# Attention's weighted sums in half-row matmul pairs, in units of 128 queries

### What is the reference?

```python
def diff_attention(q, k, v, lam):
    ...
    k1 = k[..., :QK_DIM]          # QK_DIM = 64
    k2 = k[..., QK_DIM:]
    def block(qblk):
        s1 = jnp.einsum('bqhd,bkhd->bhqk', qblk[..., :QK_DIM], k1).astype(jnp.float32) * scale
        s2 = jnp.einsum('bqhd,bkhd->bhqk', qblk[..., QK_DIM:], k2).astype(jnp.float32) * scale
        a = jax.nn.softmax(s1, axis=-1) - lam * jax.nn.softmax(s2, axis=-1)
        return jnp.einsum('bhqk,bkhv->bqhv', a.astype(v.dtype), v)   # V_DIM = 128
```

### What does the change do?

The weighted sums of a step are split by rows: keys 0 to 63 of a tile go to one bank of pO, keys 64 to 127 to the other, as pairs of 64-row matmuls. VectorE copies one bank and adds the other to it. A unit of 256 queries is now worked off as two halves of 128 queries, each with four key tiles a step (9 steps a half, 18 a unit as before); a prompt unit takes two steps instead of one, so there are 1184 steps instead of 1168. The gate projections are put into the steps in 2 parts of 4 matmuls instead of 8 parts of one, the convolution in 2 parts instead of 8.

```diff
--- before.py
+++ after.py
@@ -649,12 +649,18 @@
         n += 18
         if i % 4 == 3:
             p = i // 4
-            out.append((1, p % 4, TS + (p // 4) * TP, 1, p, n))
-            n += 1
+            out.append((1, p % 4, TS + (p // 4) * TP, 2, p, n))
+            n += 2
     return out
 
 
-NSTEP = 64 * 18 + 16
+NSTEP = 64 * 18 + 16 * 2
+
+
+def p2_part(u, s):
+
+    kind, _, _, ns, _, _ = p2_units()[u]
+    return s // (ns // 2), s % (ns // 2), 2 if kind else 4
 
 
 def p2_owner():
@@ -662,7 +668,7 @@
     return [(u, s) for u, (_, _, _, ns, _, _) in enumerate(p2_units()) for s in range(ns)]
 
 
-SIDE_PARTS = {"gate": (8, 0.216), "conv": (8, 0.30), "outT": (1, 0.20), "row": (2, 0.9), "col": (2, 1.3), "ckT": (2, 0.25)}
+SIDE_PARTS = {"gate": (2, 0.95), "conv": (2, 1.1), "outT": (1, 0.20), "row": (2, 0.9), "col": (2, 1.3), "ckT": (2, 0.25)}
 
 
 def p2_side():
@@ -946,14 +952,15 @@
             if kind == 1 and h == 0:
                 j = (q0 - TS) // TP
                 T.wait_ge(k.ld_kvp[j % 2], 48 * (j // 2 + 1))
-        if n == 16:
+        if n == 8:
             T.wait_ge(k.ckT_evac, 2)
         if n >= 2:
             T.wait_ge(k.exp_done, n - 1)
-        for t in range(2):
+        sub, ss, nt = p2_part(u, s)
+        for t in range(nt):
             for a in range(2):
-                last = T.matmul(b.pS[n % 2][:, a, t * QB:(t + 1) * QB], lhsT=keys(u, 2 * s + t)[a * 64:(a + 1) * 64, :],
-                                rhs=b.qTt[u % 4][a * 64:(a + 1) * 64, :], start=True, stop=True)
+                last = T.matmul(b.pS[n % 2][:, a, t * 128:(t + 1) * 128], lhsT=keys(u, nt * ss + t)[a * 64:(a + 1) * 64, :],
+                                rhs=b.qTt[u % 4][a * 64:(a + 1) * 64, sub * 128:(sub + 1) * 128], start=True, stop=True)
         last.then_inc(k.s_mm, 1)
 
     def weighted(n):
@@ -965,17 +972,16 @@
             T.wait_ge(k.vones, 5)
             T.wait_ge(k.ld_cv, 16 * NCT)
         T.wait_ge(k.exp_done, n + 1)
-        for a in range(2):
-            if s == 0 and u >= 1:
-                T.wait_ge(k.o_evac, 2 * (u - 1) + a + 1)
-            for t in range(2):
-                for qc in range(2):
-                    last = T.matmul(b.pO[:, a, qc * VW:qc * VW + 129],
-                                    lhsT=b.PT[n % 4][:, a * 512 + t * QB + qc * 128:a * 512 + t * QB + (qc + 1) * 128],
-                                    rhs=values(u, 2 * s + t), start=(s == 0 and t == 0 and qc == 0),
-                                    stop=(s == ns - 1 and t == 1), skip_group_check=True)
-            if a == 0 and s == ns - 1:
-                last.then_inc(k.av_half, 1)
+        sub, ss, nt = p2_part(u, s)
+        if ss == 0 and 2 * u + sub >= 1:
+            T.wait_ge(k.o_evac, 2 * (2 * u + sub))
+        for t in range(nt):
+            for a in range(2):
+                for r in range(2):
+                    last = T.matmul(b.pO[:, r, a * VW:a * VW + 129],
+                                    lhsT=b.PT[n % 4][64 * r:64 * r + 64, a * 512 + t * 128:a * 512 + (t + 1) * 128],
+                                    rhs=values(u, nt * ss + t)[64 * r:64 * r + 64, :], start=(ss == 0 and t == 0 and a == 0),
+                                    stop=(ss == ns // 2 - 1 and t == nt - 1), skip_group_check=True)
         last.then_inc(k.av_mm, 1)
 
     def side_part(m, p):
@@ -989,7 +995,8 @@
                 T.wait_ge(k.ld_h[g % 2], 16 * (g // 2 + 1))
             if p == 0 and g == 0 and j % 4 == 0:
                 T.wait_ge(k.ld_w[j // 4], 32)
-            last = T.matmul(px[:], lhsT=b.wg[:, p, j * 128:(j + 1) * 128], rhs=b.hTw[g % 2][:, p, :], start=(p == 0), stop=(p == 7))
+            for kk in range(4 * p, 4 * p + 4):
+                last = T.matmul(px[:], lhsT=b.wg[:, kk, j * 128:(j + 1) * 128], rhs=b.hTw[g % 2][:, kk, :], start=(kk == 0), stop=(kk == 7))
         elif kind == "conv":
             x = 4 * g + j
             if p == 0:
@@ -997,11 +1004,12 @@
             if x == 0 and p == 0:
                 T.wait_ge(k.wc_done, 2)
             segs = p2_conv_segments(g)
-            for o0, w0, nt, t0 in segs:
-                for jj in range(4):
-                    last = T.matmul(px[32 * jj:32 * jj + 32, o0:o0 + nt], lhsT=b.Wc[:, p, 4 * j + jj, :],
-                                    rhs=b.xc[x % 2][:, jj, w0 + 4 * p:w0 + 4 * p + nt], start=(p == 0 and o0 == 0), stop=(p == 7),
-                                    tile_position=(0, 32 * jj), skip_group_check=True)
+            for q in range(4 * p, 4 * p + 4):
+                for o0, w0, nt, t0 in segs:
+                    for jj in range(4):
+                        last = T.matmul(px[32 * jj:32 * jj + 32, o0:o0 + nt], lhsT=b.Wc[:, q, 4 * j + jj, :],
+                                        rhs=b.xc[x % 2][:, jj, w0 + 4 * q:w0 + 4 * q + nt], start=(q == 0 and o0 == 0), stop=(q == 7),
+                                        tile_position=(0, 32 * jj), skip_group_check=True)
         elif kind == "outT":
             T.wait_ge(k.onb_done, g + 1)
             pv = px[:].bitcast(BF16)
@@ -1059,11 +1067,17 @@
 
 def p2_scalar(nc, k):
     S, b = nc.scalar, k.p2
+    units, owner = p2_units(), p2_owner()
     for n in range(NSTEP):
         S.wait_ge(k.s_mm, n + 1)
         if n >= 4:
             S.wait_ge(k.av_mm, n - 3)
-        S.activation(out=b.PT[n % 4][:], in_=b.pS[n % 2][:].rearrange("p a q -> p (a q)"), func=AF.Exp, scale=0.125).then_inc(k.exp_done, 1)
+        u, st = owner[n]
+        if units[u][0] == 0:
+            S.activation(out=b.PT[n % 4][:], in_=b.pS[n % 2][:].rearrange("p a q -> p (a q)"), func=AF.Exp, scale=0.125).then_inc(k.exp_done, 1)
+        else:
+            S.activation(out=b.PT[n % 4][:].rearrange("p (a q) -> p a q", a=2)[:, :, 0:256], in_=b.pS[n % 2][:, :, 0:256],
+                         func=AF.Exp, scale=0.125).then_inc(k.exp_done, 1)
     phase_end(S, k, 2)
 
 
@@ -1074,20 +1088,22 @@
     convs = [m for m, w in enumerate(side) if w[0] == "conv"]
     outs = [m for m, w in enumerate(side) if w[0] == "outT"]
 
-    def take(u):
-        oc = b.ocp[u % 3]
-        if u >= 3:
+    def take(u, sub):
+        oc, v = b.ocp[u % 3], 2 * u + sub
+        kind, h, q0, ns, i, n0 = units[u]
+        if u >= 3 and sub == 0:
             V.wait_ge(k.o_step, 6 * (u - 3) + 3)
-        V.wait_ge(k.av_half, u + 1)
-        V.tensor_copy(out=oc[:, 0:2, 0:129], in_=b.pO[:, 0, 0:2 * VW].rearrange("p (a w) -> p a w", w=VW)[:, :, 0:129]).then_inc(k.o_evac, 1)
-        V.wait_ge(k.av_mm, units[u][5] + units[u][3])
-        V.tensor_copy(out=oc[:, 2:4, 0:129], in_=b.pO[:, 1, 0:2 * VW].rearrange("p (a w) -> p a w", w=VW)[:, :, 0:129]).then_inc(k.o_evac, 1)
+        V.wait_ge(k.av_mm, n0 + (sub + 1) * (ns // 2))
+        V.tensor_copy(out=oc[:, sub:4:2, 0:129], in_=b.pO[:, 0, 0:2 * VW].rearrange("p (a w) -> p a w", w=VW)[:, :, 0:129]).then_inc(k.o_evac, 1)
+        V.wait_ge(k.o_evac, 2 * v + 1)
+        V.tensor_tensor(out=oc[:, sub:4:2, 0:129], in0=oc[:, sub:4:2, 0:129], in1=b.pO[:, 1, 0:2 * VW].rearrange("p (a w) -> p a w", w=VW)[:, :, 0:129],
+                        op=ALU.add).then_inc(k.o_evac, 1)
 
     def combine(u):
         oc, sm, oa, ob = b.ocp[u % 3], b.sm[u % 2], b.oa[u % 2], b.ob[u % 2]
         if u >= 2:
             V.wait_ge(k.onb_done, u - 1)
-        V.wait_ge(k.o_evac, 2 * u + 2)
+        V.wait_ge(k.o_evac, 4 * u + 4)
         V.reciprocal(out=sm[:, 0:4], in_=oc[:, 0:4, 128]).then_inc(k.o_step, 1)
         V.wait_ge(k.o_step, 6 * u + 1)
         V.tensor_scalar(out=sm[:, 4:6], in0=sm[:, 2:4], scalar1=c.lamc[:, 1:2], scalar2=None, op0=ALU.mult).then_inc(k.o_step, 1)
...
@@ -1162,6 +1178,7 @@
 
     mods = [m for m, w in enumerate(side) if w[0] in ("row", "col")]
     ends = {n0 + ns - 1: u for u, (_, _, _, ns, _, n0) in enumerate(units)}
+    halves = {n0 + (j + 1) * (ns // 2) - 1: (u, j) for u, (_, _, _, ns, _, n0) in enumerate(units) for j in range(2)}
     mod_at = {}
     for x in range(8):
         n0 = side[mods[x]][3][0] - 90
@@ -1177,8 +1194,8 @@
     V.tensor_tensor(out=b.Wc[:].rearrange("p q j m -> p (q j) m"), in0=b.mask[:].unsqueeze(1).broadcast_to([128, 128, 32]),
                     in1=c.colsW[:].unsqueeze(2).broadcast_to([128, 128, 32]), op=ALU.mult).then_inc(k.wc_done, 1)
     for n in range(NSTEP + 16):
-        if n in ends:
-            take(ends[n])
+        if n in halves:
+            take(*halves[n])
         for m, w in enumerate(side):
             if w[0] == "row" and w[3][0] == n:
                 take_row(m)
...
```

More of the change, by code:

```diff
@@ L1884, in alloc_sems @@
     k.side_mm, k.macc_done, k.ld_wr, k.ld_brow = sem("side_mm"), sem("macc_done"), sem("ld_wr"), sem("ld_brow")
-    k.ckT_evac, k.exp_done, k.o_evac, k.av_half = sem("ckT_evac"), sem("exp_done"), sem("o_evac"), sem("av_half")
+    k.ckT_evac, k.exp_done, k.o_evac = sem("ckT_evac"), sem("exp_done"), sem("o_evac")
     k.wc_done, k.onb_done, k.row_half, k.row_mm = sem("wc_done"), sem("onb_done"), sem("row_half"), sem("row_mm")
```

### Where does the old version spend its time?

One profiled execution on the slowest core, in us unless ns is written; L12 is line 12 of the kernel. 1 busy time (PEld: TensorE's weight loads), 2 busy tenths in 40 slices (PEclk: granted clock), 3 DMA queues, 4 the chain that ended last, 5 costly groups with the idle time before them and its releaser, 6 DMA issues.

```text
span 3760.8 us, 77316 instructions; the slowest of 8 cores (3738.4 to 3760.8 us)
## 1 busy us (share of the span) xinstructions
PE 3421.6 (91%) x26912; PEld 1754.3 (47%) x26912; DVE 1765.7 (47%) x3100; ACT 2253.0 (60%) x3177; POOL 879.7 (23%) x954
## 2 busy tenths in 40 slices
PE   7999959999999999999995778829999999999898
PEld 6555435555555555555552333304444444444344
DVE  1555212333333334334332566607766677665665
ACT  1666547777787777877784454315555554553543
POOL 1000000100000001000001667613333333333233
PEclk9999979999999999999997889959999999999899
DMA  8555493644353444433105476650111111111111
GB/s 188 147 150 144 146 192 64 78 94 83 92 103 62 109 96 65 99 89 64 50 30 123 149 224 204 210 201 29 51 62 62 55 47 46 62 57 46 36 57 40
DMA packets 303618, 367.21 MB, mean 98 GB/s; under 512 B 90910, under 2 KB 240250, under 8 KB 302474
## 3 DMA queue, kind: packets, MB, share of 16 engines
q1 hardware_dynamic: 240026, 318.21, 28.4%
q0 software_dynamic: 63216, 44.04, 9.4%
HBM read 279.69 MB, written 131.78 MB: 109 GB/s over the span
## 4 chain that ended last, share of the span: by engine, by line
PE 62%; POOL 9%; ACT 8%; issue 7%; DVE 6%; DMA 5%; SPq 1%; POOLq 0%; DVEq 0%; ACTq 0%
PE pO L973 17%; PE pS L955 10%; PE pD L1684 9%; PE pX L992 8%; POOL actT L1642 6%; PE pa L55 3%; PE pb L55 3%; PE pX L1002 3%; ACT ta L1776 2%; ACT ta L1755 2%; PE pq L55 2%; PE pk L55 2%; PE pv L55 2%; DMA xh<-x_scr 2%; DVE ta L1838 1%
## 5 line engine op out<-in xcount | busy, mean ns | idle before, releaser
L1066 ACT ACTIVATE PT<-pS 128x1024 bf16<-128x1024 f32 x1168 | 1185.5, 1025 | 347.1 <-PE pS L955 323.5
L973 PE MATMUL pO<-Vh,PT 128*128 128x129 bf16 x8192 | 650.1, 222 | 0.5
L973 PEld LDWEIGHTS pO<-Vh,PT 128*128 128x128 bf16 x8192 | 470.7, 98 | 219.0 <-issue 217.8
L992 PE MATMUL pX<-hTw,wg 128*128 128x512 bf16 x1280 | 410.1, 379 | 17.2 <-DVE gt L1133 12.5
L955 PE MATMUL pS<-qTt,kTh 64*128 64x256 bf16 x4096 | 403.0, 275 | 11.7 <-DMA qTt<-qT_scr 10.6
L1684 PE MATMUL pD<-wdn,actT 128*128 128x512 bf16 (+2 forms) x1804 | 400.4, 380 | 3.9 <-POOL actT L1642 3.9
L1642 POOL TENSOR_TENSOR actT<-ta,tb 128x510 bf16<-128x510 f32 (+2 forms) x242 | 284.0, 1173 | 482.1 <-ACT ta L1755 400.4
L1838 DVE SCALAR_TENSOR_TENSOR ta<-pa,colsC,ta 128x510 f32<-128x510 f32 (+2 forms) x484 | 339.0, 701 | 107.2 <-ACT ta L1776 80.5
L1776 ACT ACTIVATE ta<-pa,colsC 128x510 f32<-128x510 f32 (+2 forms) x242 | 157.0, 649 | 376.4 <-POOL actT L1642 302.8
L1838 DVE SCALAR_TENSOR_TENSOR tb<-pb,colsC,tb 128x510 f32<-128x510 f32 (+2 forms) x484 | 337.6, 698 | 29.0 <-ACT tb L1776 1.8
L797 POOL TENSOR_SCALAR sm<-sm 128x2 f32<-128x2 f32 x80 | 21.4, 267 | 1390.8 <-DVE sm L1102 1161.3
(11 more groups left out here) (182 smaller groups left out, 4323.9 us busy)
## 6 DMA issues: line engine op xcount, KB each, us to landing
xt<-xs SPq DMA_DIRECT2D x40, 512.0 KB, 6.2
g_scr<-gt SPq DMA_DIRECT2D x160, 128.0 KB, 1.7
gr<-g_scr SPq DMA_DIRECT2D x80, 256.0 KB, 7.2
x3t<-xs SPq DMA_DIRECT2D x40, 512.0 KB, 5.9
x_scr<-x1t SPq DMA_DIRECT2D x40, 512.0 KB, 3.8
xh<-x_scr SPq DMA_DIRECT2D x39, 512.0 KB
xc<-gluT_scr SPq DMA_DIRECT2D x128, 135.0 KB, 3.3
wr<-w_ada SPq DMA_DIRECT2D x8, 2048.0 KB, 13.4
```

Of the source, the lines that this page charges most:

```text
L973: last = T.matmul(b.pO[:, a, qc * VW:qc * VW + 129], lhsT=b.PT[n % 4][:, a * 512 + t * QB + qc * 128:a * 512 + t * QB + (qc + 1) * 128], r ...
L992: last = T.matmul(px[:], lhsT=b.wg[:, p, j * 128:(j + 1) * 128], rhs=b.hTw[g % 2][:, p, :], start=(p == 0), stop=(p == 7))
L1066: S.activation(out=b.PT[n % 4][:], in_=b.pS[n % 2][:].rearrange("p a q -> p (a q)"), func=AF.Exp, scale=0.125).then_inc(k.exp_done, 1)
```

### How long did it take before?

| what | value |
|---|---|
| time, median of 3 runs (lowest, highest) | 3998.52 us (3762.42, 4104.71) |
| the profiled execution: time, span of its slowest core | 3762.42 us, 3760.8 us |
| spans of the 8 cores | 3738.4 to 3760.8 us |
| mean granted TensorE clock, die 0, die 1 | 0.959, 0.958 |
| TensorE matmul busy, whole span | 3421.6 us, 91% |
| ScalarE busy, whole span | 2253.0 us, 60% |
| VectorE busy, whole span | 1765.7 us, 47% |
| TensorE, ScalarE, VectorE busy in 1400 to 1800 us | 393.6, 318.3, 150.1 of 400 us |
| granted clock in 1400 to 1800 us | 1.00 |

### What did the forecast say?

The prediction took TensorE's time per step to bound the attention stage, until ScalarE's exp, some 1240 us, becomes the floor. It summed 3762 - 175 (shape changes) + 10 (added steps) + 65 (handover), about 3662 us, range 3585 to 3790.

### What happened to the run time?

Change in run time: +1.8%.

The changed kernel takes 3823.06 to 3840.39 us where the kernel before takes about 3762 us: the ratio is 1.018, with a 95% interval of 1.015 to 1.021. It is slower by 1.8%, where 3662 us was forecast.

A forecast was written before the change was run, and what follows sets the result against it.

The forecast's parts named there:

- net removal 175 us: Attention stage: half-row weighted sums share the scores' array shape, leaving shape changes only around side chunks; about 175 us saved.
- 10 us for added steps: Attention stage: sixteen more steps cost 10 us.
- Pairs of 129 columns overlap: Weighted sums in the attention stage: half-row matmul pairs run together as the scores do, so streamed columns stay the same.
- loads and matmuls issue fast enough: TensorE in attention: eight 256-column convolution matmuls in 0.33 us, shape change included, show issue keeps up; no cost charged.
- The handover of the accumulator: Half-unit ends in attention: copy, add and handoffs, less scores, cost 0.8 us at 160 ends, 130 us; 65 us charged.
- The hiding: Half-unit ends in attention: near half of the 130 us hides in steps where ScalarE has become the limit.
- Only TensorE's time counts until ScalarE's 1240 us become the floor.: Attention stage: TensorE sets the pace of each step until ScalarE's exp, some 1240 us in all, becomes the floor.
- The rival in the prediction: Weighted sums: weight loads for 129-column pairs do not overlap, adding 500 us, near 4160 us; slower by over 2% given 0.18.

### Why was the prediction wrong?

The main cause of the measured outcome: the half-row matmuls did take about 150 us of work from TensorE, and waits that the kernel did not have before took 234 us: 112 us for the accumulator to be copied and added, 90 us for ScalarE's exp, 32 us in which TensorE stood in the middle of a series of matmuls that wait for nothing, because its instructions came late. The stage grew by 55 us.

Step by step.

- *Scores and sums in one array shape save a change of shape of 0.105 us each; net removal 175 us, less 10 us for added steps.* Right in kind and nearly in size. The sums went from 0.56 to 0.46 us a step and the scores from 0.33 to 0.22 wherever no side work stands between. By the traces TensorE's own work fell by 153 us; with full rows put back on otherwise equal terms (no add) the difference was 143 us. The Trainium skill, "TensorEngine Tiling (Array Packing)", section "Key Properties", says that changing the tiling mode drains TensorE. The traces agree that a change has a price, 0.10 to 0.11 us each.
- *Pairs of 129 columns overlap, and loads and matmuls issue fast enough.* The first half held: 16 half-row matmuls take 0.46 us. The second held within a step, and failed over the stage. It was read from a stretch of eight matmuls. With 40928 instead of 26912 matmuls in the program, 9 to 16 times a core TensorE had nothing to do for 1.3 to 7.4 us, mostly shortly after GpSimd had issued weight conversions, and 90 of 97 such holds ended 1.2 to 1.6 us after an instruction packet had landed. With the conversions moved behind the loop, the holds fell from 32 to 10 us and the stage by 31 us. No term of the sum stood for this.
- *The handover of the accumulator costs 0.8 us at 160 ends, near 130 us, of which near half hides where ScalarE is the limit; charge 65.* The gross size was near: 115 us (its own terms, 2 x 0.43 + 0.2 - 0.2, give 0.86 us an end and 138 us, not 130). The hiding was the error. A wait for the accumulator and a wait for exp fall in different steps: the ends come every nine steps, the exp is short of time in the steps without side work. With the add alone left out, the waits for the accumulator fell by 57 us and the time by about 45. In the kernel before, these waits were 3 us in all, with the same two banks: each bank held one softmax's sums, the first bank's copy was released before the second bank's last sums, and each bank's next sums waited for its own copy alone. Half rows put every sum into both banks up to the last matmul, and the next sums wait for the copy and the add.
- *Only TensorE's time counts until ScalarE's 1240 us become the floor.* This is the step that failed most: the sum had nothing for it. The stage stayed far above 1240 us, and still TensorE lost 90 us to exp. A floor on the whole stage is not what binds. Scores lie in two buffers, so TensorE can be two steps ahead and no more: a step without side work now takes 0.68 us against 1.02 for an exp, and what TensorE gains there it stands and waits for; the step with a gate part takes 1.65 us, and the lead gained before is too short to feed ScalarE through it, which idles 387 us in 600 to 2000 us. With full rows a light step takes 0.89 us and that wait is 3 us. That it is the two buffers that make the difference is argued from these numbers; no run changed their number. And the 90 us are not to be had alone: with a shorter exp only 14 us of the stage came back.

Put right, the sum is 3762 - 153 + 112 + 90 + 32 - 26 = 3817 us; measured were 3823 to 3840. The 26 are waits at the side banks that went away with the coarser side parts. Against the forecast of 3662 us that is 47 us more for the handover, 90 for exp, 32 for late instructions and 12 for less work taken away (153 us, not 165), less the 26: 155 us. The waits are means over the cores, while the time is that of the slowest, where TensorE stood 48 us for instructions and not 32.

The rival in the prediction, pairs that do not overlap and 4160 us, did not come. That limits stack is shown by two runs: with the exp shortened by a fifth alone (to three quarters of the scores), the waits for exp fell by 58 us and the stage by 14, as the time in which TensorE stood for instructions rose by 25 us and the waits for the accumulator by 5; with the add left out, the exp shortened and the conversions moved, all at once, the stage fell by 131 us, where the three edits alone add up to 92. Not tried: a second accumulator, and more than two score buffers.

### What carries over to other kernels?

Where an engine is made faster in some steps, compare it step by step with its partner, over no more steps than there are buffers between them, and not as two sums over a stage. A single accumulator is hidden at an end only as far as one bank can be emptied while the other is still being filled: 3 us of waits at 80 ends before, 115 us at 160 ends when both banks were in use up to the last matmul. Halving a unit doubles the ends, and a second pass over the banks was paid for nearly in full (57 us of waits, 47 us of the stage). When a change multiplies small instructions, look at how many a microsecond the engine must be fed, and at what else loads the DMA engines then.

### What did the runs show of the hardware?

- Row pairs (64 rows each) into two banks run together at 129 columns: 16 matmuls in 0.46 us, 0.029 us each, with as many weight loads. A change between 64-row and full-row shapes took 0.10 to 0.11 us each time (scores 0.33 instead of 0.22 us, sums 0.56 instead of 0.46, four gate matmuls 0.97 instead of 0.86).
- TensorE can run out of instructions. Holds of 1.3 to 7.4 us (up to 10.7 us with the shorter exp), for which the profile shows no releaser, ended 1.2 to 1.6 us after a 16 KB instruction packet landed in 90 of 97 cases; the one shown above fell where the DMA engines were nine tenths busy. They grew with the demand: a mean of 9.5 us a core with full rows, 37 with half rows, 57 with half rows and the shorter exp; and 10 with half rows and the conversions out of the way.
- They go with the differences between the cores: in the changed kernel the core with 48 us of holds had the longest stage (1581 us), the one with 20 us the shortest (1547 us). With the conversions moved away, the eight stages lay within 16 us instead of 34.
- ScalarE's exp took 1023 ns for 128x1024 elements, 809 for 128x768 and 596 for 128x512, so by a line through the three 0.17 us of each is not for elements.
